# Second attention with queries on the partitions of its result, and key residuals ahead of the division

## What was changed

- The weighted values load the turned probabilities (128x128) as weights and stream 64 columns of V, the blocks of one head after those of the other; the result has queries on partitions and the two heads' features side by side on columns.
- VectorE multiplies this result by the reciprocals of its rows (O2), TensorE turns it, and ScalarE copies it to OT2. The spread of the reciprocals and Rs2 are gone.
- The result of a unit is turned in the next step of the loop.
- VectorE makes the key residuals right behind the keys' projection, ahead of the division.
- The factors of the second stack's norms are spread by a transposition instead of a product with the identity.
- xch, xcl and the context's part of gh and gl (now gch, gcl, buffers of their own) and the norms' work buffers lie 64 bytes further.

```diff
@@ -509,7 +509,7 @@
         m.cT, at = place(nc, region, "cT", [P, KT, TC])
-        m.xch, at = place(nc, at, "xch", [P, KT, TC], F32R)
+        m.xch, at = place(nc, at + 64, "xch", [P, KT, TC], F32R)
         v_area = at - 4 * KT * TC
@@ -542,7 +542,7 @@
         m.PT2, at = place(nc, at, "PT2", [P, 5, 4 * P])
-        m.Rs2, at = place(nc, at, "Rs2", [P, 2, P])
+        m.O2, at = place(nc, at, "O2", [P, 2, P])
         m.none, at = place(nc, at, "none", [P, 1])
@@ -579,16 +579,18 @@
         m.Qol = qol0, qol1
-        m.gh, at = place(nc, base2, "gh", [P, KT, TA], F32R)
-        m.gl, at = place(nc, at, "gl", [P, KT, TA], F32R)
+        m.gh, at = place(nc, base2, "gh", [P, KT, T], F32R)
+        m.gl, at = place(nc, at, "gl", [P, KT, T], F32R)
+        m.gch, at = place(nc, at + 64, "gch", [P, KT, TC], F32R)
+        m.gcl, at = place(nc, at, "gcl", [P, KT, TC], F32R)
         m.cg, at = place(nc, at, "cg", [P, T])
...
         assert at <= 229344, at
-        n_area = w2_area
+        n_area = w2_area + 64
         m.sq2, _ = place(nc, n_area, "sq2", [P, 2, T])
-        m.sum2, _ = place(nc, n_area + 12288, "sum2", [P, TA])
+        m.sum2, _ = place(nc, w2_area + 12288, "sum2", [P, TA])
         m.xn2, _ = place(nc, n_area + 4096, "xn2", [P, 2, T])
...
@@ -1270,8 +1272,8 @@
                 for b in range(span_of(name)[0] // P):
-                    last = pe.matmul(ps[4 + number % 4][:, b * P:(b + 1) * P],
-                                     m.roots[:, number % 4, b:b + 1].broadcast_to([P, P]), ident, start=True, stop=True)
+                    last = pe.transpose(ps[4 + number % 4][:, b * P:(b + 1) * P],
+                                        m.roots[:, number % 4, b:b + 1].broadcast_to([P, P]), ident)
                 last.then_inc(s.n_spread, 1)
@@ -1359,8 +1361,7 @@
                                         factor = m.both[:, 0:2, :].rearrange("p a b -> p (a b)")[:, b0 + b:b0 + b + 1]
-                                        last = pe.matmul(ps[bank][:, b * P:(b + 1) * P], factor.broadcast_to([P, P]), ident,
-                                                         start=True, stop=True)
+                                        last = pe.transpose(ps[bank][:, b * P:(b + 1) * P], factor.broadcast_to([P, P]), ident)
                                 last.then_inc(s.n_spread, 2)
@@ -1494,29 +1495,27 @@
                 def weighted(u):
 
                     p, qb, side = units[u]
+                    pe.wait_ge(s.on_ready, unit0 + u)
                     pe.wait_ge(s.o2_ready, unit0 + u)
                     pe.wait_ge(s.p2_dve, projected_by(BY_DVE, l, p - p % 2, 6))
                     pe.wait_ge(s.p2_act, projected_by(BY_ACT, l, p - p % 2, 7))
-                    n = blocks2(l, u)
-                    for b in range(n):
-                        c, par = b // 4, b % 2
-                        if b % 4 == 0:
-                            copied2(pe, RING2["T", l, u, c])
+                    blocks = blocks2(l, u) // 2
+                    for par in range(2):
                         col = (2 * (p % 4) + par) * VH
-                        mm = pe.matmul(ps[6][VH * par:VH * (par + 1), 0:P], m.V4[:, 4 * side + b // 2, col:col + VH],
-                                       m.PT2[:, CHUNK2[l, u, c] % 5, (b % 4) * P:(b % 4 + 1) * P],
-                                       start=b < 2, stop=b >= n - 2)
-                        if b % 4 >= 2:
-                            mm.then_inc(s.pv2_done, 1)
-
-                def denominators(u):
-
-                    pe.wait_ge(s.rden2_ready, unit0 + u + 1)
-                    for par in range(2):
-                        c = 2 * (u % 4) + par
-                        last = pe.matmul(ps[6][VH * par:VH * (par + 1), P:2 * P],
-                                         m.rden2[:, c:c + 1].broadcast_to([P, VH]), ident, start=True, stop=True)
-                    last.then_inc(s.r2_done, 1)
+                        for b in range(blocks):
+                            c, at = divmod(2 * b + par, 4)
+                            if par == 0 and at == 0:
+                                copied2(pe, RING2["T", l, u, c])
+                            mm = pe.matmul(ps[6][:, VH * par:VH * (par + 1)], m.PT2[:, CHUNK2[l, u, c] % 5, at * P:(at + 1) * P],
+                                           m.V4[:, 4 * side + b, col:col + VH], start=b == 0, stop=b == blocks - 1)
+                            if at == 3:
+                                mm.then_inc(s.pv2_done, 1)
+
+                def turn_back(u):
+
+                    pe.wait_ge(s.on_ready, unit0 + u + 1)
+                    pe.wait_ge(s.o2_ready, unit0 + u)
+                    pe.transpose(ps[6][:, P:2 * P], m.O2[:, u % 2, :], ident).then_inc(s.ot_done, 1)
 
                 for n in range(4):
                     project(0, n)
@@ -1534,6 +1533,8 @@
                         logits(u + 1, 1)
+                    if u >= 2:
+                        turn_back(u - 2)
                     if u < len(units) and blocks2(l, u) > 4:
@@ -1542,9 +1543,9 @@
                         weighted(u - 1)
-                        denominators(u - 1)
                     if here["end"] is not None:
                         project(p + 1, here["end"])
+                turn_back(len(units) - 1)
                 pe.wait_ge(s.o2_ready, unit0 + len(units))
@@ -1648,8 +1649,10 @@
                         g, side, n, c0, _ = order[at]
+                        gh, gl = (m.gch, m.gcl) if side else (m.gh, m.gl)
+                        at_ = 0 if side else c0
                         return columns2((tl[f"down{c}"] + at) % 4, slot, kts, (g % 2) * P, 256,
-                                        lambda k: m.gh[:, k, c0:c0 + n], lambda k: m.gl[:, k, c0:c0 + n], n, **part_of)
+                                        lambda k: gh[:, k, at_:at_ + n], lambda k: gl[:, k, at_:at_ + n], n, **part_of)
 
@@ -2085,16 +2088,15 @@
                     at, chunk = RING2["T", l, u, c], CHUNK2[l, u, c]
                     act.wait_ge(s.t2_done, at + 1)
                     if chunk >= 5:
-                        act.wait_ge(s.pv2_done, 2 * (chunk - 4))
+                        act.wait_ge(s.pv2_done, chunk - 4)
                     act.activation(m.PT2[:, chunk % 5, :], ps[4 + at % 2][:, :], ACT.Copy).then_inc(s.t2_act, 1)
 
-                def denominators(u):
-
-                    unit = unit0 + u
-                    act.wait_ge(s.r2_done, unit + 1)
-                    if unit >= 2:
-                        act.wait_ge(s.o2_ready, unit - 1)
-                    act.activation(m.Rs2[:, u % 2, :], ps[6][:, P:2 * P], ACT.Copy).then_inc(s.r2_copied, 1)
+                def turned_back(u):
+
+                    p, qb, side = units[u]
+                    c0 = side * T + qb * P
+                    act.wait_ge(s.ot_done, unit0 + u + 1)
+                    act.activation(m.OT2[:, p, c0:c0 + P], ps[6][:, P:2 * P], ACT.Copy).then_inc(s.o2_ready, 1)
 
                 for n in range(4):
                     projected(0, n)
@@ -2112,14 +2114,14 @@
                         exponential(u + 1, 0)
                     if u < len(units) and blocks2(l, u) > 4:
                         copy(u, 1)
+                    if u >= 2:
+                        turned_back(u - 2)
                     if here["mid"] is not None:
                         projected(p + 1, here["mid"])
                     if u + 1 < len(units):
                         exponential(u + 1, 1)
                     if u < len(units) and blocks2(l, u) > 8:
                         copy(u, 2)
-                    if u:
-                        denominators(u - 1)
                     if here["end"] is not None:
                         projected(p + 1, here["end"])
                     if u < 2:
@@ -2133,6 +2135,7 @@
                         act.dma_start(m.dft[:, :], io["c_dft"]).then_inc(s.dft_in, 16)
+                turned_back(len(units) - 1)
 
...
@@ -2984,16 +2987,17 @@
                     at, chunk = RING2["T", l, u, 0], CHUNK2[l, u, 0]
                     dve.wait_ge(s.t2_done, at + 1)
                     if chunk >= 5:
-                        dve.wait_ge(s.pv2_done, 2 * (chunk - 4))
+                        dve.wait_ge(s.pv2_done, chunk - 4)
                     nc.vector.tensor_copy(m.PT2[:, chunk % 5, :], ps[4 + at % 2][:, :]).then_inc(s.t2_dve, 1)
 
                 def normalized(u):
 
-                    p, qb, side = units[u]
-                    c0 = side * T + qb * P
-                    dve.wait_ge(s.pv2_done, 2 * (CHUNK2[l, u, blocks2(l, u) // 4 - 1] + 1))
-                    dve.wait_ge(s.r2_copied, unit0 + u + 1)
-                    TT(m.OT2[:, p, c0:c0 + P], ps[6][:, 0:P], m.Rs2[:, u % 2, :], ALU.mult).then_inc(s.o2_ready, 1)
+                    c = 2 * (u % 4)
+                    dve.wait_ge(s.pv2_done, CHUNK2[l, u, blocks2(l, u) // 4 - 1] + 1)
+                    if unit0 + u >= 2:
+                        dve.wait_ge(s.ot_done, unit0 + u - 1)
```

(19 more changed lines are left out.)

## The program it belongs to

```python
def mla_attend(q_nope, q_rope, k_nope, k_rope, v):
    s = jnp.einsum('bqhd,bkhd->bhqk', q_nope, k_nope) + jnp.einsum('bqhr,bkr->bhqk', q_rope, k_rope)
    p = jax.nn.softmax(s.astype(jnp.float32) * SOFTMAX_SCALE, axis=-1).astype(v.dtype)
    return jnp.einsum('bhqk,bkhd->bqhd', p, v)

def second_block(x, c, ctx, ...):
    for l in range(DEPTH):                       # 2 layers
        ...                                      # norms, input projection, latent queries, keys and values
        att_l = blocked_attention(qn_l, qr_l, k_nope_all, k_rope_all, v_all)   # 512 queries, 512 + 256 keys
        mix_l = jnp.concatenate([four_l, att_l], axis=-1) @ w_out[l]
        x = x + gt1 * mix_l
        x = x + gt2 * conv_ffn(modulate(rms_norm(x, g_ffn[l]), sh2, sc2), ...)
        if not last:
            att_c = mla_attend(qn_c, qr_c, kn_c, kr_c, v_c)                    # 256 queries, 256 keys
            ...                                  # the same for ctx
    return rms_norm(x, g_final)
```

## Where the time went without the edit

| what | value |
| --- | --- |
| median of 3 runs | 3487.32 us (3484.31 to 3488.87) |
| the profiled execution's own time | 3491.64 us |
| its span | 3489.9 us |
| PE busy | 3382.3 us, 97%, 20116 instructions |
| PEld (weight loads) busy | 2800.3 us, 80% |
| DVE busy | 2072.6 us, 59%, 3301 instructions |
| ACT busy | 1368.0 us, 39%, 2166 instructions |

### Its profile

One profiled execution on the slowest core, in us unless ns is written; L12 is line 12 of the kernel. 1 busy time (PEld: TensorE's weight loads), 2 busy tenths in 40 slices (PEclk: granted clock), 3 DMA queues, 4 the chain that ended last, 5 costly groups with the idle time before them and its releaser, 6 DMA issues.

```text
span 3489.9 us, 53630 instructions
## 1 busy us (share of the span) xinstructions
PE 3382.3 (97%) x20116; PEld 2800.3 (80%) x20116; DVE 2072.6 (59%) x3301; ACT 1368.0 (39%) x2166; POOL 161.8 (5%) x39
## 2 busy tenths in 40 slices
PE   8999999999999999999999999999999989999998
PEld 7766888888877678888888777988888877788887
DVE  7876557444778745645566655653544666556546
ACT  6556333222464543322212554341322336534323
POOL 2311000000133010000000000000000000000000
PEclk9999999999999999999999999999999999999999
DMA  3245233222223633322221001121121210113222
GB/s 143 85 158 203 102 119 108 97 96 96 85 97 106 230 118 117 129 97 96 97 97 37 25 13 57 49 73 61 61 72 49 73 61 25 57 62 108 97 97 85
DMA packets 45782, 317.13 MB, mean 91 GB/s; under 512 B 5008, under 2 KB 7312, under 8 KB 8464
## 3 DMA queue, kind: packets, MB, share of 16 engines
q1 hardware_dynamic: 44720, 307.07, 24.7%
q10 hardware_dynamic: 864, 7.31, 0.5%
HBM read 312.26 MB, written 2.10 MB: 90 GB/s over the span
## 4 chain that ended last, share of the span: by engine, by line
PE 83%; DVE 9%; ACT 4%; issue 3%; DVEq 2%; DMA 1%; POOL 0%; SPq 0%; ACTq 0%; POOLq 0%
PE psum L810 22%; PE psum L811 22%; PE psum L814 22%; PE psum L1469 2%; PE psum L1506 2%; DVE MA L2475 2%; PE psum L1490 1%; PE psum L1296 1%; PE psum L894 1%; PE psum L957 1%; ACT whi L1689 1%; DVE BQK L2239 1%; PE psum L1288 1%; PE psum L1289 1%; PE psum L1432 1%
## 5 line engine op out<-in xcount | busy, mean ns | idle before, releaser
L810 PE MATMUL psum<-xh,whi 128*128 128x512 f32 (+1 forms) x2224 | 854.7, 386 | 2.7 <-issue 1.6
L811 PE MATMUL psum<-xl,whi 128*128 128x512 f32 (+1 forms) x2224 | 848.6, 384 | 0.0
L1689 ACT ACTIVATE whi<-wst 128x2048 fp32r<-128x2048 f32 x231 | 441.2, 1910 | 554.9 <-PE psum L814 533.9
L2221 DVE TENSOR_TENSOR wlo<-wst,whi 128x2048 fp32r<-128x2048 f32 x197 | 451.3, 2291 | 173.4 <-ACT whi L1689 171.9
L814 PE MATMUL psum<-xh,wlo 128*128 128x512 f32 (+1 forms) x2224 | 536.4, 383 | 0.1
L810 PEld LDWEIGHTS psum<-xh,whi 128*128 128x128 f32 x2224 | 418.7, 188 | 94.5 <-issue 13.7
L811 PEld LDWEIGHTS psum<-xl,whi 128*128 128x128 f32 x2224 | 418.7, 188 | 81.4 <-issue 1.0
L814 PEld LDWEIGHTS psum<-xh,wlo 128*128 128x128 f32 x2224 | 409.9, 188 | 82.2 <-POOL wlo L775 0.5
L775 POOL TENSOR_TENSOR wlo<-wst,whi 128x2048 fp32r<-128x2048 f32 x34 | 161.1, 4737 | 1083.8 <-ACT whi L1689 1083.5
L810 PE MATMUL psum<-gh,whi 128*128 128x512 f32 (+1 forms) x576 | 186.0, 340 | 1.0 <-DVE gl L3155 1.0
L810 PE MATMUL psum<-uh,whi 128*128 128x512 f32 x480 | 186.9, 389 | 0.0
(11 more groups left out here) (407 smaller groups left out, 5808.1 us busy)
## 6 DMA issues: line engine op xcount, KB each, us to landing
wst<-weights SPq DMA_DIRECT2D x287, 1024.0 KB, 4.8
dft<-c_dft ACTq DMA_DIRECT2D x2, 2688.0 KB, 9.1
hT<-x_t SPq DMA_DIRECT2D x4, 512.0 KB, 8.1
wst<-weights SPq DMA_DIRECT2D x2, 512.0 KB, 5.8
cT<-ctx_t ACTq DMA_DIRECT2D x1, 1024.0 KB, 7.1
out<-hT SPq DMA_DIRECT2D x1, 1024.0 KB, 4.9
out<-hT SPq DMA_DIRECT2D x2, 512.0 KB, 3.4
masks<-c_masks SPq DMA_DIRECT2D x1, 644.0 KB, 11.5
```

The source lines that it names most:

```text
L810: pe.matmul(out, weights(m.whi, k), head(k), start=opens and n == 0, stop=False)
L811: pe.matmul(out, weights(m.whi, k), tail(k), start=False, stop=False)
L1689: act.activation(m.whi[:, slot, :], m.wst[:, slot, :], ACT.Copy).then_inc(s.hi_ready, 1)
L2221: TT(m.wlo[:, slot, :], m.wst[:, slot, :], m.whi[:, slot, :].bitcast(F32), ALU.subtract).then_inc(s.lo_ready, 1)
```

## Expected

The prediction took TensorE to bound the second attention, with weight loads bounding the weighted values. From 3487 us, 75 - 19 + 7 - 5 - 11 - 10 = +37 gave 3524 us, range 3486 to 3545.

## Timing with the edit

Run time went up by 1.9%.

The changed kernel takes 3553.26 us (median of 4 runs, 3551.68 to 3555.24), the kernel before 3488.1 us: a ratio of 1.0186, 95% interval 1.0171 to 1.0202. The change costs about 65 us.

A forecast was written before the change was run, and what follows sets the result against it.

The forecast's parts named there:

- the main cause: Second attention, weighted values: full 128x128 probability blocks loaded as weights, with 64 columns of V streaming, lengthen TensorE's work; +75 us.
- The term for the loads: Weighted values on TensorE: 24 x 0.117 = 2.81 us a unit, 1.45 us more in 48 units, a third in 12; +75 us.
- The savings: Key-residual waits behind the division go, -11 us; norm factors spread by transposition need some 42 fewer instructions, -5 us.
- The step that failed: TensorE's other idle time, 13.8 us in the first layer: longer products may hide some 10 us in both layers.
- the turned-back result: Second attention on TensorE: one transposition more, 0.12 us, 60 times; +7 us.
- the denominators that are gone: Second attention: spreading the denominators, 0.32 us from their start to the next work, is taken away 60 times; -19 us.
- The rival: Weighted values: second instruction skips its load or loads hide, products stay at 1.36 us; 3454 us, chance of faster 0.16.

## Review

### Why the prediction named the right cause and the wrong size

The forecast was 3524 us, slower by 37, with a range of 3486 to 3545; the kernel takes 3553.26. The direction and the main cause were right, and the size was too small.

**The main cause** is the width of the weight loads. With V as the weight, a load has 64 columns, and 24 instructions of a unit take 1.36 us. With the probabilities as the weight it has 128, and they take 2.67 us, although only half as many columns stream. Two runs show that it is the load. With twice the streamed columns and the same loads the 24 instructions still take 2.67 us. With half the width of the loads and the same streaming they take 1.51 us, and the kernel 3480.34 us in place of 3553.26. (The width of a load is also the number of partitions that its product writes; no run tells the two apart.) Nothing but the orientation costs: without it the other parts of the change take the kernel from about 3490 to 3475.13 us.

**The term for the loads** was forecast as 24 x 0.117 = 2.81 us a unit, from four full loads with one streamed column, and +75 us in all. Measured are 111 ns and 48 x 1.31 + 12 x 0.32 = 67 us. The step was right, and 8 us too high.

The Trainium skill, "TensorE: Matmul & The Clock Gate", section "LDWEIGHTS (loading the stationary operand)", gives columns / 1.2 as the ns of a load; the estimate by it is 107 ns for 128 columns and 53 for 64, and the 111 and 63 ns measured here agree roughly, 4 and 10 ns above. The Trainium skill, "TensorEngine Tiling (Array Packing)", section "When to Use Tiling", advises for a streamed operand of 64 columns or fewer to swap the operands and to tile by columns. The kernel before is in that form, with the two heads on the two halves of the result's partitions, and its 57 against 111 ns agree with the advice.

**The savings** were forecast as 11 us for key residuals and 5 for the spreading of norm factors. With all parts but the orientation the kernel gained 15 us (interval of the ratio 0.9938 to 0.9972, so 10 to 22 us), and TensorE's idle time in the two stages fell from 30.1 to 19.3 us: right in the sum. No run tells the two savings and the moved buffers apart.

**The step that failed** is what the forecast made of the waits. It took 10 us off because "longer products may hide" that much of TensorE's other idle time, it priced the turned-back result at 7 us of TensorE's own work, with no wait for its copy, and the clock had no term. Measured, the orientation added 13 us of idle time in the two stages (32.3 us against 19.3), and some 13 us more were lost to a lower clock. The chain is seen in the changed kernel at its longest stall (timeline, all engines but the weight loads):

```profile
1946.30 0.29 DVE L2999 TENSOR_TENSOR O<-psum,rden 128x128 f32<-128x128 f32 x1 [3.86 <-PE psum L1509]
1946.51 2.35 DVE L2937 TENSOR_TENSOR wlo<-wst,whi 128x1024 fp32r<-128x1024 f32 x2
...
1947.46 0.27 PE L1518 MATMUL psum<-cst,O 128*128 128x128 f32 x1
1948.78 0.42 DVE L2975 CUSTOM_DVE_ANT_0 S<-psum,none 128x256 f32<-128x256 f32 x1
...
1949.30 0.51 ACT L2083 ACTIVATE S<-S,nmax 128x256 f32<-128x256 f32 x1 [3.23 <-DVE rden L2983]
...
1949.80 0.26 ACT L2099 ACTIVATE OT<-psum 128x128 f32<-128x128 f32 x1
...
1950.16 3.18 PE L1509 MATMUL psum<-V,PT 128*128 128x64 f32 x20 [2.42 <-issue]
```

VectorE divides when the products are done. Behind the division it makes residuals of weights for 2.35 us, and only then the minimum that the exponential needs. ScalarE holds the copy of the turned result behind that exponential, although TensorE had turned it by 1947.73. The next products go to the same bank and wait for the copy, until 1950.16. The profile calls this "issue", because the wait is one of several semaphores, but the copy ends at 1950.06, and products that start right behind such a copy are seen elsewhere too (one ends at 2019.61, the products start at 2019.71).

The length of the products does not make this stall. In the run with loads of half the width VectorE waits 2.58 us before the same division in place of 3.86, and the stall stays:

```profile
1944.29 0.26 ACT L2099 ACTIVATE OT<-psum 128x128 f32<-128x128 f32 x1
...
1944.64 2.06 PE L1509 MATMUL psum<-V,PT 128*64 128x64 f32 x24 [2.29 <-issue]
```

What makes it is that the copy stands behind an exponential, which waits for VectorE: with the turn and the copy moved ahead of that exponential, TensorE idles 12.5 us in the two stages in place of 32.3.

Then the clock: over slices of 4 us behind this stretch the granted clock reads 0.83, 0.50 and 0.82.

```profile
1941.00:1945.00 4.00, 3.05 (x26) 1.00 0.00 0
1945.00:1949.00 4.00, 2.73 (x21) 1.00 0.00 0
1949.00:1953.00 4.00, 2.84 (x20) 0.83 0.65 240
1953.00:1957.00 4.00, 4.00 (x17) 0.50 0.07 27
1957.00:1961.00 4.00, 3.59 (x16) 0.82 0.00 2
```

Before it fell, TensorE had been busy for 3.05 and 2.73 of 4 us. At the lower of its two levels (1.2 of 2.4 GHz) the work on TensorE took nearly twice as long, loads as well: the eight loads of a unit of four products took 1.78 us there (from 2169.57 us), and 0.97 us at full clock (from 2013.62 us).

**The sum by what was measured**, for both attention stages together, against the kernel with all parts but the orientation: 471.2 against 393.8 us, +77. Idle time makes up 13 of it. The lowered clock makes up about 13 as well: 4% of 264.1 and 207.1 us is 19 us lost, against 1% of 219.2 and 2% of 174.6, 6 us; the clocks are read to one hundredth, so this is an estimate of some 3 us either way. The rest, 51 us, is TensorE's own work, where the terms of the sum (67 for the loads, -19 for the denominators that are gone, +7 for turning back, 60 times 0.11 us) make 55. Thus the forecast was short by the 26 us of waits and clock, and by the 10 us that it took off in their place, less some 8 us by which the loads were overpriced.

The run with the result turned and copied earlier, ahead of the second logits and of the next exponential, shows this part apart: 3512.04 us, 41 less than the changed kernel, with 20 us less idle time and about 15 us less lost to the clock in the two stages. Against 3475.13 us with the old orientation, the new one still costs 37 us there, with those waits gone. (TensorE is busy for 45 us more than with the old orientation there, at nearly the same clock, where the terms of the sum make 55; the difference is not explained.) So the waits, with the clock that went with them, explain why the loss is 65 and not some 24 us, and the loads why there is a loss at all: with loads of half the width, and the copy left where it was, the kernel stood at 3480.34 us. That run gained 73 us though its idle time stayed (32.0 us): 56 us are the 1.16 us less in each of the 48 units of twelve products, and about 14 are the clock, which lost some 5 us in its stages in place of 19. The clock's share thus goes with either change, which is why the gains of the two runs, 73 and 41 us, are together more than the 78 us that the orientation costs.

**The rival** that the second instruction of a product doesn't pay for its load, or that loads hide, fell: 1248 loads of 128 columns are in the profile, and the instructions start 111 ns apart.

### What to carry to other kernels

Where few columns stream, price a product by the columns of its weight, not by those that stream, and look for rows with full loads and almost nothing streamed: they gave 117 ns where 111 came out. When an operand order is turned, keep the narrow operand as the weight. And when a result takes one hop more to another engine and back through the same bank, look at what stands ahead of that hop on the other engine's list: here an exponential stood there, and moving the turn and its copy ahead was worth 41 us.

### What the runs showed of the hardware that was not expected

With twice the streaming the kernel was 10 us faster (3543.56 against 3553.26 us, one run). The waits are the same, with a gap of 2.48 us ahead of the products at 1950.15 us, and the clock falls there too, but it comes back sooner. The same slices of that run:

```profile
1949.00:1953.00 4.00, 2.85 (x13) 0.62 0.73 248
1953.00:1957.00 4.00, 4.00 (x26) 0.95 0.05 18
1957.00:1961.00 4.00, 3.34 (x22) 1.00 0.01 2
```

With 64 streamed columns the slice from 1953 to 1957 us ran at 0.50 throughout, and here at 0.95. The granted clock over the two stages is 0.99 and 0.98, against 0.96 and 0.96. With loads of half the width it came back sooner as well, behind the gap of 2.29 us:

```profile
1945.00:1949.00 4.00, 4.00 (x29) 0.57 0.61 248
1949.00:1953.00 4.00, 3.41 (x22) 1.00 0.01 2
```

So nearly the same idle time (32 to 33 us in the two stages of all three runs) cost some 19 us of clock in the changed kernel, and some 7 and 5 us in these two: the waits alone do not set what the clock costs. Why it came back sooner is open: no run here separates the work done in these slices from the moment at which the clock fell.
